# The 31-tap depthwise convolution put wholly on TensorE, two token phases per contraction

**Profiler page.** The page is one execution under the profiler, slowest core; times in us unless marked ns, Lnnn a source line. Parts: engine busy times, 40 slices in busy tenths (PEclk is TensorE's granted clock), DMA queues, the critical chain, the costliest instruction groups (busy, mean ns, idle before and its releaser), DMA issues.

```text
span 2213.4 us, 33901 instructions; the slowest of 8 cores (2175.2 to 2213.4 us)
## 1 busy us (share of the span) xinstructions
PE 2136.2 (97%) x11570; PEld 977.4 (44%) x11570; DVE 1059.3 (48%) x1453; ACT 911.0 (41%) x1442; POOL 651.5 (29%) x551
## 2 busy tenths in 40 slices
PE   6999999999897999989999999999999999999997
PEld 2444444344343444434444444444444444444456
DVE  2111363813355033722568547853686366743604
ACT  1111232463334633454336533563347334642473
POOL 1000040504423044603433134404450444040232
PEclk9999999999999999999999999999999999999999
DMA  9997759899779888887757555665657555545466
GB/s 159 144 147 130 194 155 196 220 177 209 157 225 190 177 205 205 215 196 194 236 202 199 180 193 196 188 190 181 199 178 204 186 186 184 174 140 177 147 213 225
DMA packets 114889, 413.40 MB, mean 187 GB/s; under 512 B 14624, under 2 KB 61984, under 8 KB 74784
## 3 DMA queue, kind: packets, MB, share of 16 engines
q1 hardware_dynamic: 89280, 301.05, 44.0%
q0 software_dynamic: 15072, 91.30, 24.2%
q10 hardware_dynamic: 10368, 18.88, 2.4%
HBM read 452.07 MB, written 58.79 MB: 231 GB/s over the span
## 4 chain that ended last, share of the span: by engine, by line
PE 85%; DMA 8%; DVE 2%; ACT 2%; issue 1%; POOL 1%; SPq 0%; ACTq 0%; DVEq 0%; POOLq 0%
PE ps L575 81%; PE ps L629 5%; DMA wsl<-wbf 4%; DMA wbf<-wsl 2%; DMA h<-wblk 1%; POOL u L1131 1%; DVE sgt L886 1%; DMA u0d<-cvb 1%; ACT tA L732 0%; DVE u L883 0%; SPq L1235 0%; ACT rstd L732 0%; ACT u L732 0%; DMA rep<-u0d 0%; DVE cvb L883 0%
## 5 line engine op out<-in xcount | busy, mean ns | idle before, releaser
L575 PE MATMUL ps<-xbf,wsl 128*128 128x512 bf16 x2624 | 587.9, 381 | 14.0 <-DMA wsl<-wbf 9.9
L575 PE MATMUL ps<-bx,wsl 128*128 128x512 bf16 x2560 | 574.8, 381 | 26.3 <-DMA wsl<-wbf 23.0
L575 PE MATMUL ps<-h,wsl 128*128 128x512 bf16 (+1 forms) x2752 | 543.6, 359 | 0.9 <-ACT h L732 0.9
L732 ACT ACTIVATE tA<-ps 128x512 f32<-128x512 f32 x448 | 263.9, 593 | 390.4 <-PE ps L575 379.9
L575 PEld LDWEIGHTS ps<-xbf,wsl 128*128 128x128 bf16 x2624 | 254.3, 98 | 327.8 <-issue 31.8
L575 PEld LDWEIGHTS ps<-bx,wsl 128*128 128x128 bf16 x2560 | 248.2, 98 | 338.2 <-issue 47.6
L575 PEld LDWEIGHTS ps<-h,wsl 128*128 128x128 bf16 x2752 | 269.2, 98 | 271.4 <-issue 1.1
L1131 POOL TENSOR_TENSOR u<-u,mu 128x512 f32<-128x512 f32 (+1 forms) x74 | 99.5, 1344 | 531.8 <-ACT rstd L732 531.6
L575 PE MATMUL ps<-xbf,h 128*128 128x512 bf16 x1024 | 227.1, 383 | 17.2 <-DMA h<-wblk 17.2
L1131 POOL TENSOR_TENSOR res<-res,mu 128x512 f32<-128x512 f32 x112 | 160.4, 1432 | 277.7 <-ACT rstd L732 277.5
L732 ACT ACTIVATE sq<-res 128x512 f32<-128x512 f32 x112 | 69.7, 630 | 350.1 <-DVE res L886 308.1
(11 more groups left out here) (67 smaller groups left out, 1346.8 us busy)
## 6 DMA issues: line engine op xcount, KB each, us to landing
wsl<-wbf SPq DMA_DIRECT2D x227, 1024.0 KB, 6.0
wsl<-wblk POOLq DMA_DIRECT2D x37, 1024.0 KB, 14.3
rep<-u0d SPq DMA_DIRECT2D x256, 135.0 KB, 4.3
wbf<-wblk POOLq DMA_DIRECT2D x20, 1024.0 KB, 21.1
yblk<-res ACTq DMA_DIRECT2D x56, 256.0 KB, 5.0
xbf<-xblk POOLq DMA_DIRECT2D x13, 1024.0 KB, 13.5
wbf<-wsl SPq DMA_DIRECT2D x12, 1024.0 KB, 9.3
xft<-xblk POOLq DMA_DIRECT2D x32, 256.0 KB, 6.5
```

What stands on the lines that cost most here:

```text
L575: ins = e.matmul(out, lhsT=l, rhs=r, start=start and k == 0, stop=stop and k == len(pairs) - 1)
L732: e.activation(out=out, in_=in_, func=func, bias=bias, scale=scale).then_inc(sem[name], 1)
```

**Starting point.**

| | before |
|---|---|
| measured, median of three | 2217.23 us |
| the profiled execution's own time | 2214.94 us |
| span of its slowest core | 2213.4 us (cores 2175.2 to 2213.4) |
| TensorE matmul busy | 2136.2 us, 97% |
| VectorE busy | 1059.3 us, 48% |
| ScalarE busy | 911.0 us, 41% |
| GpSimd busy | 651.5 us, 29% |
| DMA packets, bytes | 114889, 413.40 MB |
| mean granted TensorE clock of that core | 0.988 |

**Computes.**

```python
p = x @ w_in                    # [B_a | C_a | v_a | val_b | gate_b | g_a | g_b]
y_a = (b_a * causal_depthwise_conv(c_a * v_a, conv_a_w)) @ w_out_a       # 3 taps
u = val_b * sigmoid(gate_b)
u = causal_depthwise_conv(u, conv_b_w) + conv_b_bias                     # 31 taps
u = silu(layernorm(u, ln_b_gamma, ln_b_beta))
y_b = u @ w_out_b
x = layernorm(alpha * x + (sigmoid(g_a) * y_a + sigmoid(g_b) * y_b) @ w_o, ...)
x = layernorm(alpha * x + relu(x @ w_up) ** 2 @ w_down, ...)
```

**Change tried.** The contraction holds 16 channels x 2 token phases (even, odd) x 4 shifts, its 32 output columns are 16 channels x 2 phases, and a step covers 4 shifts of token pairs on 256 columns. Four steps cover the 31 taps in every pass, so a block takes 2 halves x 4 steps x 4 column tiles = 32 matmuls of 256 columns, where it took 32 (passes 0 to 3) or 24 (4 to 7) of 512. VectorE's taps and `un` are gone.

Tokens lie phase by phase in every tile. The convolution's output has 64 channels x 2 phases on the partitions, and `u` keeps that order through LayerNorm and Silu. The Silu writes bf16 into `u` itself, and two transfers per block, issued on ScalarE (`mv`), bring it into `bx`; `yb` waits for all 16 of the pass. `fin C` comes at step 28 of the up-projection and not after the first down-projection. The eviction and the Silu become two instructions each.

```diff
-KS = 8
-KE = 6
-KD = KB - 4 * KE
-RW = T + 4 * KS - 4
+KS = 4
+RW = H + 4 * KS - 4
...
-        rep = [sb(f"rep{i}", [128, 4, RW], BF16) for i in range(NREP)]
+        rep = [sb(f"rep{i}", [128, 8, RW], BF16) for i in range(NREP)]
...
-                    for k in range(k0, KS):
-                        for g in range(4):
-                            ins = e.matmul(b[32 * g:32 * g + 32, :], lhsT=cwrep[:, j, g * KS + k, :],
-                                           rhs=rep[r][:, g, 4 * k:4 * k + T], start=k == k0, stop=k == KS - 1,
-                                           tile_position=(0, 32 * g))
+                    for gh in range(2):
+                        for k in range(KS):
+                            for g in range(4):
+                                ins = e.matmul(b[32 * g:32 * g + 32, col[gh]],
+                                               lhsT=cwrep[:, j, (4 * gh + g) * KS + k, :],
+                                               rhs=rep[r][:, 4 * gh + g, 4 * k:4 * k + H],
+                                               start=k == 0, stop=k == KS - 1, tile_position=(0, 32 * g))
...
                     b = bank("yb", i, j)
-                    q.wait_ge("appC", no["appC", i, 7])
+                    q.wait_ge("mv", 256 * (i + 1))
...
-                    f(u[:, j, :], b[:, :], AF.Identity, "conv_u", bias=pv[:, 0, j:j + 1])
...
+                        q.wait_ge("mv", 256 * i)
+                    for gh in range(2):
+                        f(u[:, j, col[gh]], b[:, col[gh]], AF.Identity, f"conv_u{gh}", bias=pvm[:, 0, j, gh:gh + 1])
...
-                    if i > 0:
-                        q.wait_ge("up", no["up", i - 1, 31])
-                    f(bx[:, j, :], u[:, j, :], AF.Silu, "appC", bias=pv[:, 2, j:j + 1], scale=pv[:, 1, j:j + 1])
+                    for gh in range(2):
+                        f(bxm(j, gh), u[:, j, col[gh]], AF.Silu, f"appC{gh}",
+                          bias=pvm[:, 2, j, gh:gh + 1], scale=pvm[:, 1, j, gh:gh + 1])
+                elif kind == "mv":
+                    i, j = a
+                    for gh in range(2):
+                        q.wait_ge(f"appC{gh}", no["appC", i, j])
+                        if i > 0:
+                            q.wait_ge("up", no["up", i - 1, 31])
+                        e.dma_start(out=bx[64 * gh:64 * gh + 64, j, :], in_=bxm(j, gh)).then_inc(sem["mv"], 16)
...
-                    for k in range(lo, hi):
...
-                        stt(u[:, j, :], un[r][:, k:k + T], cwn[:, j, k:k + 1], u[:, j, :], ALU.mult, ALU.add, "taps")
...
-                    load(u0d[j, :, HL + i * T:HL + (i + 1) * T], ust(k, j), ud(k, j)[0])
+                    load(u0d[j].rearrange("(c f) n -> c f n", f=2)[:, :, n0:n0 + H],
+                         ust(k, j).rearrange("p (f n) -> p f n", f=2), ud(k, j)[0])
```

More of the change, by code:

```diff
@@ L88, in flush @@
         while len(self.held) > keep:
-            self.add(*self.held.pop(0))
+            step = self.held.pop(0)
+            self.add(*step)
+            if step[0] == "appC":
+                self.add("mv", *step[1:])
     def norm(self, todo, n):
@@ L104, in conv @@
             self.add("spread", i + 1, j + NREP - 8)
[L105 to L112, removed]
         self.add("stC", i, j)
@@ L169, in make @@
                 add("S3", i, j)
[L170 to L180, removed]
+                if not last and j in (1, 3, 5):
+                    self.conv(i + 1, j // 2)
                 if not last and i > 0:
@@ L212, in make @@
                         add("x", i + 2, None)
-                    if i + 1 < HY and j in (2, 5):
+                    if j in (2, 5):
                         self.conv(i + 1, 3 + j // 4)
@@ L233, in make @@
                     add("cvt", DN0 + 4 + f // 16)
-                if i + 1 < HY:
+                if not last:
                     if f in (8, 16, 24):
                         self.conv(i + 1, 4 + f // 8)
[L237 to L242, removed]
+                    if f == 28:
+                        add("fin", "C", i + 1)
                 if last and f == 5:
@@ L250, in make @@
                     self.down(i, e_)
[L251 to L255, removed]
+                    self.norm(todo_c, 3 if i == LAST - 1 and e_ > 0 else 2)
+                    if e_ == 4:
                         self.flush()
@@ L389 @@
 f halo halo2 a s3 stat conv o up dn dh
-tanh small conv_u conv_q cpy sig upa mix_q dn_q dh_q norm appC appM appLb appD dout
-prep cwrep gated smalld taps sumS sumQ mixa mrg res_m res_d rvar cenLd appLr dres dsub1 dmul1
+tanh small cu conv_q cpy sig upa mix_q dn_q dh_q norm appC appM appLb appD dout
+prep cwrep gated smalld sumS sumQ mixa mrg res_m res_d rvar cenLd appLr dres dsub1 dmul1
 ones sumQp cenC cenM cenD cenLp cenH
-x0a w0a xh c_id c_cwb c_cwa c_pv c_cwn ol
+x0a w0a xh c_id c_cwb c_cwa c_pv c_pvm mv ol
 """.split()
@@ L435, in build_nc @@
         sgt = [sb(f"sgt{i}", [128, T], F32) for i in range(2)]
-        cvb = [sb(f"cvb{i}", [128, T + 2], BF16) for i in range(2)]
+        cvb = [sb(f"cvb{i}", [128, 2, H + 1], BF16) for i in range(2)]
         cvh = sb("cvh", [128, 8, 2], BF16)
-        cwrep = sb("cwrep", [128, 8, 4 * KS, 32], BF16)
-        rep = [sb(f"rep{i}", [128, 4, RW], BF16) for i in range(NREP)]
+        cwrep = sb("cwrep", [128, 8, 8 * KS, 32], BF16)
+        rep = [sb(f"rep{i}", [128, 8, RW], BF16) for i in range(NREP)]
         apre = sb("apre", [128, 8, T], BF16)
@@ L452, in build_nc @@
         wsl = [sb(f"wsl{i}", [128, 4096], BF16) for i in range(NS)]
-        cwn = sb("cwn_s", [128, 8, KD], F32)
-        un = [sb(f"un{i}", [128, NW], BF16) for i in range(NUN)]
+        pvm = sb("pvm_s", [128, 3, 8, 2], F32)
         cwa = sb("cwa_s", [128, 8, KA], F32)
-        pv = sb("pv_s", [128, 7, 8], F32)
+        pv = sb("pv_s", [128, 4, 8], F32)
         ones = sb("ones", [128, 128], BF16)
+        onesp = sb("onesp", [128, 128], BF16)
         ps = [st.enter_context(nc.psum_tensor(f"ps{i}", [128, T], F32)) for i in range(NBANK)]
-        ident4 = xft[0][:, 0:32]
+        same = xft[0][:, 0:16 + 128]
         hsm = [xft[1][:, HL * i:HL * i + HL] for i in range(2)]
-        u0h = [cvb[1][:, HL * i:HL * i + HL] for i in range(8)]
-        cwb = sq[1][:, 0:8 * 4 * KS].rearrange("p (j k) -> p j k", k=4 * KS)
+        u0h = [cvb[1][:].rearrange("p a n -> p (a n)")[:, HL * i:HL * i + HL] for i in range(8)]
+        cwb = sq[1][:].rearrange("p (j k f) -> p j k f", k=8 * KS, f=2)
         xap = [apre[:, 4 + 2 * k:6 + 2 * k, :].rearrange("p a n -> p (a n)").bitcast(F32) for k in range(2)]
@@ L467, in build_nc, with bxm @@
         col = (slice(0, H), slice(H, T))
+        def bxm(j, gh):
+            return u[:, j, col[gh]].bitcast(BF16)[:, 0:H]
         def ust(k, j):
@@ L711, in pe @@
                     q.wait_ge("ones", 1)
[L712 to L717, removed]
+                    q.wait_ge("prep", 2)
+                    for r, (g, t) in enumerate((("sm", "sumS"), ("se", "sumQ"))):
+                        b = bank(g, x, i)
+                        q.wait_ge(t, no[t, x, i, 7])
+                        if x == "C":
+                            mms(b[:, 0:H], [(onesp[:, :], sbf[r][:, c]) for c in col]).then_inc(sem[g], 1)
+                        else:
+                            mms(b[:, :], [(ones[:, :], sbf[r][:])]).then_inc(sem[g], 1)
                 elif kind == "dfin":
@@ L740, in act @@
             q.wait_ge("c_pv", 16)
+            q.wait_ge("c_pvm", 16)
             for s in P.steps:
@@ L760, in act @@
                     if i > 0:
-                        q.wait_ge("appC", no["appC", i - 1, j])
-                    f(u[:, j, :], b[:, :], AF.Identity, "conv_u", bias=pv[:, 0, j:j + 1])
[L763 to L767, removed]
+                        q.wait_ge("mv", 256 * i)
+                    for gh in range(2):
+                        f(u[:, j, col[gh]], b[:, col[gh]], AF.Identity, f"conv_u{gh}", bias=pvm[:, 0, j, gh:gh + 1])
                     t = slot(P.sq, sq, ("C", i, j), sq_taken)
-                    q.wait_ge("taps", KD * (8 * (i - HY) + j + 1))
+                    q.wait_ge("conv_u1", no[s])
                     f(t[:], u[:, j, :], AF.Square, "conv_q")
@@ L949, in dve @@
                     if n > 0:
[L950 to L954, removed]
+                        q.wait_ge("conv_q", no["conv", i, n])
+                        q.wait_ge("conv_u1", no["conv", i, n])
                         sum_q("C", i, n)
                         sum_s("C", i, n, u[:, n, :], u[:, n - 1, :])
-                elif kind == "taps":
-                    i, j, lo, hi = a
-                    r = (8 * i + j) % NUN
-                    q.wait_ge(("un", r), 16 * ((8 * (i - HY) + j) // NUN + 1))
-                    q.wait_ge("conv_u", no["conv", i, j])
-                    for k in range(lo, hi):
-                        if ntap:
-                            q.wait_ge("taps", ntap)
```

(66 more changed lines are left out.)

68 lines of the change are left out of this document (31 added, 37 removed).

**Outcome.** The edit cost 1.5% of the run time.

| | before | changed |
|---|---|---|
| measured, median | 2213.14 us (4 runs beside it) | 2256.57 us (4 runs) |
| ratio to before, 95% interval | | 1.0151 (1.0076 to 1.0225) |
| measured a second time | 2218.65 us | 2247.60 us, ratio 1.0106 (1.0066 to 1.0146) |
| span of the slowest core in the profile | 2213.4 us | 2253.3 us (core 6; cores 2197.4 to 2253.3) |
| TensorE matmul busy | 2136.2 us | 2143.5 us |

The kernel became slower by 1 to 1.5 per cent, where 1.7 per cent less was forecast.

The account below looks back on a forecast made before the run. The prediction took TensorE, busy 97% of the span, to bound the kernel: 2217 us less 45 for the convolution plus 8 (5 for transfers, 3 for yb's wait) gave 2180 us, with a range of 2145 to 2216 us.

Parts of the forecast that it names:

- The step that failed: Whole kernel: TensorE, busy 97% of the span, bounds it, so the 192.6 us of taps VectorE loses are worth almost nothing.
- the sum: Whole kernel: 2217 us, less 45 for the convolution on TensorE, plus 8 for transfers and waits, makes 2180 us.
- The convolution's own price: Convolution matmuls on TensorE: about 125 ns a group, 64 us in place of 109.3, saving 45 us (28 to 53).
- a floor of 56: Convolution on TensorE: 512 groups at 110 ns, the time of a single stream of 256 columns, make 56 us.
- a ceiling of 81 us: Convolution on TensorE: shortest matmuls follow each other at 39 ns, so a group might take up to 158 ns, 81 us.
- The rival: Convolution on TensorE: groups stay issue-bound at 244 ns, 125 us in all; with 15 us of transfer waits, 2248 us; no separate chance.
- The transfers: Transfer queues: twice as many, half as long runs in spreads and stores, plus 128 new small transfers, add 5 us.
- The wait of mixer B's output projection (yb) for its transfers: At yb: mostly covered, only passes 0 and 7 have little slack; 3 us allowed beside the Silu's present 3.2 us.

**Why the prediction was wrong.**

**The main cause.** Mixer A has a short convolution of its own, with 3 taps, on VectorE. With tokens laid out phase by phase its middle tap needs the other phase, so the change splits one VectorE instruction per block there into two, and the stage of mixer A's projections has no room for it. With only this split undone the kernel took 2196.95 us, 0.65 per cent under the kernel before (ratio 0.9935, 0.9909 to 0.9962), where the full change is 1.1 to 1.5 per cent over it: by these ratios the split is worth 38 to 48 us. Putting only the split into the kernel before, with its tokens in order, made that slower by 22 us (ratio 1.0096, 1.0075 to 1.0116). Each mixer A stage of the later passes takes 51.8 us with the split and 44.8 without: 7 us, of which 4.5 are waits of TensorE for VectorE and 2.8 the lower clock behind the wait.

**The step that failed.** The prediction held that TensorE bounds the kernel, and that VectorE's time therefore does not count. Over the span that was so: VectorE was busy 48 per cent. In the mixer A stage it was not. A window of that stage in pass 5 of the kernel before, slowest core (window, length, busy us of PE, PEld, DVE, ACT, POOL, granted clock, DMA share, GB/s):

```profile
1380.40:1422.40 42.00, 42.00 (x195) 18.97 (x194) 34.51 (x52) 21.17 (x31) 27.49 (x20) 1.00 0.50 161
```

VectorE was busy 34.5 of 42.0 us, and its instructions there run one by one in turns with GpSimd's centering of the residual. With two tap instructions a block of 128 channels took VectorE 6.1 us against TensorE's 5.3; the buffers between the two hid this lag of 0.8 us a block, and in passes 4 to 7 TensorE did not wait there. With three it took 8.55 us, and in each stage of passes 2 to 7 TensorE waited about 3.7 us in one piece. The 192.6 us of taps taken from VectorE lay in other stages and could not help this one. The split itself was not in the sum at all.

The Trainium skill states the rule behind this on its page "SBUF — State Buffer", section "Who interferes with whom": a VectorE instruction with two SBUF inputs contends with a GpSimd instruction that reads SBUF. The trace agrees: the tap instructions, with both inputs in SBUF, took 4.40 us for three beside GpSimd and 1.74 us without it, while the product with one input in PSUM took 0.68 to 0.69 us in either case.

**The convolution's own price: right in kind, a little off in size.** It was put at 64 us, down from 109.3, with a floor of 56 and a ceiling of 81 us. It took 69.9 us, 137 ns for a group of four matmuls of 256 columns and not 125. The gain is 39.4 us. The rival, that a group stays bound by issue at 244 ns, is refuted.

**Where the gain lies was not asked.** It was taken as one sum off the end. In passes 4 to 7 VectorE had held 7 of the 31 taps, so there TensorE saves only 1.48 - 1.06 us a block. From the down-projection of pass 3 to the end TensorE's convolutions went from 35.5 to 25.4 us. With the split undone and the new transfers behind the Silu left out, that stretch fell from 950.5 to 937.0 us, by 13.5 us: 10.1 are the convolutions, and a wait of 3.2 us for the Silu of pass 7, which the kernel before still had, is gone too. The larger part of the gain, 29 us, lies in the earlier passes, and they do not turn it into time: in the same run pass 3's down-projection still started at 1256.6 us on the slowest core (1252.2 before the change), while TensorE waited 45.9 us for weights. Only with the stores of the first stage also made whole was it 1231.2 us, and the kernel 1.3 per cent faster than before (2186.22 us, ratio 0.9869). The medians of the eight cores say the same: 1236.9 us before, 1235.3 and 1217.9.

**The transfers: 5 us were allowed.** Each store of the first stage writes two half-sized runs in place of one. In the second profile of the change such stores landed up to 104 us after their issue, until VectorE had no free buffer and TensorE waited 17.2 us. With whole stores alone that wait was gone. The end did not follow: the ratio stayed at 1.0131 (1.0094 to 1.0168).

**The wait of mixer B's output projection (yb) for its transfers: 3 us were allowed, beside 3.2 of before.** The 128 transfers that bring the Silu's result into place made TensorE wait 12.8 us on the slowest core, 16.2 in the second profile. In the late stretch they cost 6 us (964 against 958). Left out alone they brought the kernel to 2213.35 us, a ratio of 1.0014, so more of their cost lies in the early passes; left out beside the split they brought nothing that can be measured (0.9927 against 0.9935). How these early costs share out stays open: on the slowest core each lands where another transfer is the next to wait for. Open too is why cores 6 and 7 began at a clock of 0.81 in the first profile of the change; a second profile did not show it. Those two cores ended last there (2231.3 and 2253.3 us, the others at 2219.5 or earlier), so a part of the first measurement's 1.5 per cent is theirs.

**The sum for the later passes closes.** From the down-projection of pass 3 to the end: 950.5 before, 13.5 less by what the change gains there, 21 more by three mixer A stages of 7 us, 6 more by the transfers behind the Silu: 964, as measured.

**What to carry to other kernels.**

Before an engine is called off the path, read its busy time in each stage to which the change adds an instruction; a mean of 48 per cent hid a stage at 82. Count instructions and not columns alone where VectorE with two SBUF inputs runs beside GpSimd: here a tap instruction of 256 columns took 1.31 us there and one of 512 took 1.57. Place a saving in the passes it falls in, and ask of each what would end last if the saved engine were faster.

**What the runs showed of the hardware.**

- A VectorE tap instruction of 256 columns cost nearly as much as one of 512 while GpSimd worked beside it: 1.31 against 1.57 us at the median in the changed kernel, where without GpSimd they took 0.48 and 0.75 us. Three (two of 256, one of 512) took 4.40 us, two of 512 took 3.25 us.
- The turn-taking also drew in the multiplication of one input, the same instruction in both kernels: beside GpSimd it took 0.47 us at the median in the kernel before and 1.57 us with only the split put into it; without GpSimd it took 0.48 us in both. So the split cost more than its own instruction.
- Waits of 3.7 us of TensorE were followed by a lower clock: a granted clock of 0.68 over a window of 10 us, and 48 matmuls in 13.36 us in place of 10.53.
- Four column tiles of 32 columns with 256 moving columns each took 137 ns a group, against 110 ns for a single stream of 256 columns.
- Half as many bytes per run in the spreads and the first stage's stores did not raise the share of time of the transfer queue as a whole (44.0 per cent before, 43.2 in the second profile after, with 126656 packets where there were 89280), yet the slowest landing on the slowest core rose from 68 to 104 us. With the stores alone made whole again it was 75 us.
